# A ring of six expert rows in place of eight, and two query pieces kept on chip

## The chip, the cores and the metric

The kernel runs on one core of one Trainium2 chip. The metric is the device time of one launch in microseconds (us): the median of the runs shown. Beside the time there is one profiled execution, whose trace gives every instruction on the engines (TensorE, VectorE, ScalarE, GpSimd, and SyncE, which only issues transfers), every transfer, and the TensorE clock that was granted.

## The reference, cut to what matters

One decoder layer over 512 tokens of width 1024, all in float32. Token mixing comes first: an input projection, gated linear attention, stick-breaking attention, an output projection, a LayerNorm. The change touches the second sub-layer, which picks experts for each token and adds up their rows:

```python
qry = (xt @ w_query).reshape(T, PEER_HEADS, 2, PEER_HALF)            # 8 heads, 256 columns each
scores = jnp.einsum('thpc,hpnc->thpn', qry, sub_keys)
s_top, i_top = lax.top_k(scores, PEER_TOPK)                          # 16 of 128, twice
cand = s_top[:, :, 0, :, None] + s_top[:, :, 1, None, :]             # 256 pairs
best, pos = lax.top_k(cand, PEER_TOPK)                               # 16 experts for each head
gate = jax.nn.softmax(best, axis=-1)
u = expert_u[ib]                                                     # 128 rows for each token
h = jax.nn.gelu(jnp.einsum('tkd,td->tk', u, xb), approximate=False)
out = jnp.einsum('tk,tkd->td', gb * h, expert_v[ib])
```

Each token reads 128 rows of u and 128 of v, 1024 floats each, at places that depend on the token. That is 512 x 128 x 8 KB, 536.9 MB in all.

## The kernel before, in words

The 512 tokens go in four blocks of 128, one token to a partition. For a block, one *expert row* is a gather: GpSimd issues an indirect transfer (line 514) that brings 128 rows of 8 KB, u and v of one expert for each token, 1 MB in all. There are 128 such expert rows in a block (`SLOTS`), 512 in the kernel.

They land in a ring of `RING = 8` places of 1 MB each (`rows`; 8 KB on each of 128 partitions), at place n % 8. Two of them are worked off in one *tick* (`GROUP = 2`), 64 ticks in a block:

- `dot` (line 1181): VectorE waits for the landing and forms u . x for each token.
- `weigh` (lines 941 to 951): ScalarE takes the gelu of both, multiplies by the gates and writes each weight as a diagonal 128 x 128 matrix into `diag`.
- `values` (line 740): TensorE multiplies that diagonal with the two halves of v and adds into two PSUM banks. In blocks 0 to 2 a few rows (48 in all) are added by VectorE instead (`add`, line 1194).

The gather for row n waits until row n - 8 has been used, that is, until `values` or `add` has counted it (`v_done`, `add_done`). With eight places, eight rows are either on their way or landed and in work.

The experts of head h of a block must be known before its 16 gathers. This is the *route*: `query` (line 708: eight k-slices of `w_query`, 16 matmul records), two transposes and two score products on TensorE, and the top-16 searches on VectorE. It is spread over the ticks ahead of the head's rows. The 1 MB of `w_query` that a head needs is loaded again in each of the four blocks, by SyncE (line 423), into one of three piece buffers (`wst`, `WST = 3`). The 1 MB pieces of the output projection go through the same three buffers in the same order: when piece n has been used, piece n + 3 is loaded.

During the ticks of block b, token mixing for block b + 1 runs between the expert work (`stick`, `finish`, and `linear` in block 0). All of it is put in one list, `PLAN`, in an order written by `window` and `make_plan`, and every engine walks through that list in order, with semaphores between engines. SyncE walks through it too: an entry for a load waits for its semaphore, and the entries behind it wait with it.

Before the blocks, `opening` computes the input projections. The ring's memory is then used for `w_in` pieces and for x transposed: the latter lies in what are ring places 6 and 7 (columns 12288 to 16383). The first gathers wait for the last projection that reads their place.

Of the kernel before, what the change touches and what calls it, by code (L numbers as in the profile page):

```python
# [25 lines left out]
LOWEST = -3.0e38  # L26
MASKED = -1.0e30

RING = 8
GROUP = 2  # L30
TICKS = SLOTS // GROUP
PIECE = 2048
# [175 lines left out]
def window(b):  # L208

    ticks, early = [[] for _ in range(TICKS)], []  # L210
    pairs = []
    if b:
        pairs += [(1, ("ffn", b - 1)), (1, ("variance2", b - 1)), (2, ("root2", b - 1)), (3, ("normalise2", b - 1)),
                  (3, ("store", b - 1))]
    pairs.append((10 if b else 0, ("acc", b)))
    if b < NB - 1:
        if b == 0:
            more, t = linear()
            more.append((t, ("load_late", 0)))
        else:  # L220
            more, t = [(1, ("load_x", b + 1))], 2
        pairs += more
        more, t1 = stick(b + 1, t)
        last, t2 = finish(b + 1, t1)
        stretch = (X1T_AT - 2 - t) / (t2 - t)
        assert stretch >= 1, (b, t2)
        pairs += [(t + int((at - t) * stretch), step) for at, step in sorted(more + last, key=lambda pair: pair[0])]
        pairs += [(X1T_AT, ("turn_x1", b + 1)), (X1T_AT + 1, ("copy_x1T", b + 1))]
    heads = [(b, h) for h in range(1, PH)] + [(b + 1, 0)] * (b < NB - 1)
    for r, head in enumerate(heads):  # L230
        for i, step in enumerate(ROUTE):
            pairs.append((8 * (r + 1) - QUERY_LEAD + i, (step, head)))
    for at, step in sorted(pairs, key=lambda pair: pair[0]):
        if at >= 0:
            assert at < TICKS
            ticks[at].append(step)
        else:
            early.append((TICKS + at, step))
    return ticks, early
# [23 lines left out]
for _step, _arg in PLAN:  # L263
    _seen[_step] = _seen.get(_step, 0) + 1
    ORD[_step, _arg] = _seen[_step]
PIECES = [_s for _s in PLAN if _s[0] in ("mix", "query")]
PIECE_AT = {_s: _i for _i, _s in enumerate(PIECES)}


def hybrid_layer(nc, x, xT, w_in, w_gate, b_gate, gains, w_out, ln, w_query, keysT, experts, out):  # L270
    ctx = ExitStack()
    with ctx:
# [5 lines left out]

        bank = [ctx.enter_context(nc.psum_tensor(f"bank{i}", [P, 512], F32)) for i in range(8)]

        ring = sb("ring", [P, RING * 2 * D])
        wst = sb("wst", [P, WST * PIECE])
        stick_sb = sb("stick_sb", [P, 6144])
        linear_sb = sb("linear_sb", [P, 7936])
# [3 lines left out]
        ln1 = sb("ln1", [P, 2, D])  # L288
        keys = sb("keys", [P, 2 * PH * NKEYS])
        x1T = sb("x1T", [P, KC, P])  # L290
        diag = sb("diag", [P, RING, P])
        og = sb("og", [P, 512])
        os_ = sb("os", [P, 512])
        ogT = sb("ogT", [P, NB - 1, 4, P])
# [29 lines left out]
        wa = wst[:, 4096:4096 + KC * RANK].rearrange("p (k n) -> p k n", k=KC)  # L324
        wg = wst[0:RANK, 4096 + KC * RANK:4096 + KC * RANK + 2 * P]
        rows = [ring[:, i * 2 * D:(i + 1) * 2 * D] for i in range(RING)]
        piece = [wst[:, i * PIECE:(i + 1) * PIECE] for i in range(WST)]

        qsT = stick_sb[:, 0:2048].rearrange("p (h t) -> p h t", h=4)
# [23 lines left out]
        def wT(n):  # L353
# [21 lines left out]

        head_in = [sem(f"head_in{i}") for i in range(PARTS)]
        w_in_sem = {g: sem(f"w_in_{g}") for g in ("ks", "vs", "qk", "vg", "gg")}
        wa_in, ln1_in, ln2_in, keys_in, gT_in, bg_in = (
            sem(n) for n in ("wa_in", "ln1_in", "ln2_in", "keys_in", "gT_in", "bg_in"))
        x_in = [sem(f"x_in{i}") for i in range(2)]  # L380
        piece_in = [sem(f"piece_in{i}") for i in range(WST)]
        act_steps, dve_steps, pool_steps, made = (sem(n) for n in ("act_steps", "dve_steps", "pool_steps", "made"))
# [20 lines left out]
        @block.sync  # L403
        def _(sp_eng):
            xT_v = xT.rearrange("(k p) t -> p k t", p=P)
            w_v = w_in.rearrange("(k p) n -> p k n", p=P)
            wo_v = w_out.rearrange("(k p) n -> p k n", p=P)
            wq_v = w_query.rearrange("(k p) n -> p k n", p=P)
            x_v = x.rearrange("(b p) d -> b p d", p=P)
            out_v = out.rearrange("(b p) d -> b p d", p=P)  # L410

            def load_w(g):
                sp_eng.dma_start(w_buf[g], w_v[:, :, COLS[g]:COLS[g] + 512]).then_inc(w_in_sem[g], 16)

            def load_piece(i):
                step, (b, j) = PIECES[i]
                if step == "mix":
                    src = wo_v[:, 2 * j:2 * j + 2, :]
                    dst = piece[i % WST].rearrange("p (k n) -> p k n", k=2)
                else:  # L420
                    src = wq_v[:, :, j * QW:(j + 1) * QW]
                    dst = piece[i % WST].rearrange("p (k n) -> p k n", k=KC)
                sp_eng.dma_start(dst, src).then_inc(piece_in[i % WST], 16)

            def load_ln(dst, first, done):
                for i in range(2):
                    row = ln[first + i:first + i + 1, :].rearrange("a d -> (a d)").partition_broadcast(P)
                    sp_eng.dma_start(dst[:, i, :], row).then_inc(done, 16)

            for i in range(PARTS):  # L430
                ks = slice(i * KC // PARTS, (i + 1) * KC // PARTS)
                sp_eng.dma_start(xT_sb[:, ks, :], xT_v[:, ks, :]).then_inc(head_in[i], 16)
                sp_eng.dma_start(w_buf["qs"][:, ks, :], w_v[:, ks, C_QS:C_QS + 512]).then_inc(head_in[i], 16)
            for g in ("ks", "vs", "qk"):
                load_w(g)
            with nc.allow_non_contiguous_dma(reason="16 columns, and gains by channel"):
                sp_eng.dma_start(wa, w_v[:, :, C_A:C_A + RANK]).then_inc(wa_in, 16)
                sp_eng.dma_start(gT[:], gains.rearrange("(k p) -> p k", p=P)).then_inc(gT_in, 16)
            sp_eng.dma_start(wg, w_gate).then_inc(wa_in, 16)
            sp_eng.dma_start(bg[:], b_gate).then_inc(bg_in, 16)  # L440
            sp_eng.wait_ge(proj_done, 4)
            load_w("vg")
            sp_eng.dma_start(keys[:], keysT).then_inc(keys_in, 16)
            sp_eng.dma_start(x_sb[0], x_v[0]).then_inc(x_in[0], 16)
            sp_eng.wait_ge(proj_done, 8)
            load_w("gg")
            sp_eng.wait_ge(proj_done, TILE_AT["qk", 3] + 1)
            load_piece(0)
            load_piece(1)
            sp_eng.wait_ge(u_ready, 2)  # L450
            load_piece(2)
            sp_eng.wait_ge(qk_ready, 1)
            load_ln(ln1, 0, ln1_in)

            for step, arg in PLAN:
                if step in ("mix", "query"):
                    n = PIECE_AT[step, arg]
                    if n + WST < len(PIECES):
                        sp_eng.wait_ge(mixed if step == "mix" else q_done, ORD[step, arg])
                        load_piece(n + WST)  # L460
                elif step == "load_late":
                    sp_eng.wait_ge(gated, ORD["gate", (NB - 1, 0)])
                    sp_eng.wait_ge(go_ready, NB)
                    sp_eng.dma_start(x_sb[1], x_v[1]).then_inc(x_in[1], 16)
                    load_ln(ln2, 2, ln2_in)
                elif step == "load_x":
                    sp_eng.wait_ge(dot_done, (arg - 1) * TICKS)
                    sp_eng.wait_ge(acc_made, arg - 1)
                    sp_eng.dma_start(x_sb[arg % 2], x_v[arg]).then_inc(x_in[arg % 2], 16)
                elif step == "store":  # L470
                    sp_eng.wait_ge(y_ready, arg + 1)
                    sp_eng.dma_start(out_v[arg], acc[:]).then_inc(stored, 16)
            sp_eng.wait_ge(stored, 16 * NB)
# [44 lines left out]
        def _(pe):  # L518
# [176 lines left out]
                mm.then_inc(x1T_done, 1)  # L695

            def query(b, h):
                n = PIECE_AT["query", (b, h)]
                if h == 0:
                    pe.wait_ge(x1T_copied, b + 1)  # L700
                    if b == 0:
                        pe.wait_ge(gla_copied, 1)
                if n >= 0 and (b or h):
                    pe.wait_ge(sc_copied, b * PH + h)
                pe.wait_ge(piece_in[n % WST], 16 * (n // WST + 1))
                wq = piece[n % WST].rearrange("p (k n) -> p k n", k=KC)
                for k in range(KC):
                    mm = t.matmul(bank[ROUTE_BANK][:, 0:QW], x1T[:, k, :], wq[:, k, :], start=k == 0, stop=k == KC - 1)  # L708
                mm.then_inc(q_done, 1)
# [69 lines left out]
        def _(act):  # L779
# [154 lines left out]

            def weigh(g):
                b, i0 = g // TICKS, g % TICKS * GROUP
                s0 = i0 % RING
                act.wait_ge(dot_done, g + 1)
                if g == 0:
                    act.wait_ge(su_ready, 7)  # L940
                st(a.activation(acts[:, s0:s0 + GROUP], dots[:, s0:s0 + GROUP], ACT.Gelu))  # L941
                st.wait()
                for i in range(i0, i0 + GROUP):
                    s, col = i % RING, (b % 2) * SLOTS + i
                    ins = a.activation(wts[:, s:s + 1], acts[:, s:s + 1], ACT.Copy, scale=gates[:, col:col + 1])  # L945
                ins.then_inc(wt_done, 1)
                act.wait_ge(wt_done, g + 1)
                for i in range(i0, i0 + GROUP):
                    s = i % RING
                    if not is_added(b, i):  # L950
                        a.activation(diag[:, s, :], ident[:], ACT.Copy, scale=wts[:, s:s + 1]).then_inc(diag_done, 1)  # L951

# [338 lines left out]
```

## Time and profile before

| | |
|---|---|
| time, median of 3 runs | 1672.43 us (1671.85 to 1673.41) |
| the profiled execution's own time | 1668.21 us |
| its span, first to last instruction | 1666.2 us |
| TensorE matmul busy | 1389.1 us, 83% |
| VectorE busy | 1055.7 us, 63% |
| ScalarE busy | 662.9 us, 40% |
| GpSimd busy | 602.6 us, 36% |
| moved by DMA | 610.16 MB, mean 366 GB/s |
| chain of work that ended last | TensorE 42%, DMA 37%, VectorE 8%, ScalarE 7% |

Busy shares are means over the whole span. The chain is followed back from the last instruction, at each step to what released it. An engine's idle time costs something only if the engine, or what waits for it, sets the end. The DMA share of a stretch is the mean busy share of the core's 16 DMA engines. It is worked out from the packets' times and can come out a little over 1.

### The profile page before, as it was taken

What the parts mean: (1) busy time and instruction counts of PE and PEld (TensorE: products, weight loads), DVE (VectorE), ACT (ScalarE), POOL (GpSimd) and SP (SyncE); (2) the same over time, 40 slices, a digit from 0 to 9 for tenths busy, and PEclk for the clock granted to TensorE, in tenths of its full rate; (3) what the DMA queues carried; (4) which work ended last, traced back from release to release, by engine and by line L of the source; (5) the groups of instructions that cost most, each with busy time, mean ns of one, the idle gap of its engine ahead of it and who ended that gap; (6) DMA issues with size and microseconds to landing.
All of it is one profiled execution on the core that took longest, in us unless ns stands there. A gap on an engine that the chain in (4) does not pass through costs nothing.

```text
span 1666.2 us, 12735 instructions
## 1 busy us (share of the span) xinstructions
PE 1389.1 (83%) x3756; PEld 664.6 (40%) x3756; DVE 1055.7 (63%) x2408; ACT 662.9 (40%) x1713; POOL 602.6 (36%) x529
## 2 busy tenths in 40 slices
PE   8999979898877889988877788898677788788775
PEld 3444445453333344443333334453333343343322
DVE  0003247776766777776777677677877776677654
ACT  0222225763333358633332376543332333333322
POOL 0000014444344444443434433344444343443541
PEclk9999999999899899998988999999888999999999
DMA  8214359999999999999999999899999999999995
GB/s 284 109 58 144 127 189 390 385 415 414 412 411 414 416 421 415 409 416 412 411 417 416 416 415 382 334 404 417 411 413 416 416 408 416 415 422 422 416 423 216
DMA packets 122934, 610.16 MB, mean 366 GB/s; under 512 B 11617, under 2 KB 44401, under 8 KB 57201
## 3 DMA queue, kind: packets, MB, share of 16 engines
q0 software_dynamic: 73728, 536.90, 78.5%
q1 hardware_dynamic: 49136, 72.44, 12.4%
q8 instruction: 30, 0.49, 0.1%
q14 instruction: 40, 0.32, 0.0%
HBM read 607.21 MB, written 2.10 MB: 366 GB/s over the span
## 4 chain that ended last, share of the span: by engine, by line
PE 42%; DMA 37%; DVE 8%; ACT 7%; issue 3%; POOL 3%; SPq 0%; DVEq 0%; POOLq 0%; ACTq 0%
DMA ring<-in_experts_dram,idx 36%; PE bank L740 23%; PE bank L536 5%; PE bank L539 4%; DVE ring L1181 4%; POOL ring L514 3%; PE bank L708 3%; PE bank L682 2%; ACT small L945 1%; ACT diag L951 1%; PE bank L590 1%; PE bank L619 1%; ACT L941 1%; PE bank L603 1%; ACT L834 1%
## 5 line engine op out<-in xcount | busy, mean ns | idle before, releaser
L740 PE MATMUL bank<-ring,diag 128*128 128x512 f32 x1856 | 923.7, 645 | 252.0 <-ACT diag L951 242.9
L514 POOL DMA_INDIRECT ring<-in_experts_dram,idx x512 | 599.7, 1171 | 1033.5 <-PE bank L740 672.9
L740 PEld LDWEIGHTS bank<-ring,diag 128*128 128x128 f32 x1856 | 363.8, 204 | 740.0 <-issue 384.1
L1181 DVE CUSTOM_DVE_ANT_0 ring<-ring,linear_sb 128x1024 f32<-128x1024 f32 x256 | 311.4, 1222 | 199.8 <-DMA ring<-in_experts_dram,idx 199.1
L1181 DVE CUSTOM_DVE_ANT_0 ring<-ring,x_first 128x1024 f32<-128x1024 f32 x256 | 309.9, 1222 | 161.7 <-DMA ring<-in_experts_dram,idx 160.7
L941 ACT ACTIVATE small<-small 128x2 f32<-128x2 f32 x256 | 51.9, 203 | 671.1 <-DVE small L1181 670.0
L951 ACT ACTIVATE diag<-ident,small 128x128 f32<-128x128 f32 x464 | 163.6, 395 | 8.4
L945 ACT ACTIVATE small<-small 128x1 f32<-128x1 f32 x512 | 122.8, 287 | 8.4
L708 PE MATMUL bank<-wst,x1T 128*128 128x256 f32 x512 | 117.6, 383 | 0.5 <-DVE rt L1117 0.5
L708 PEld LDWEIGHTS bank<-wst,x1T 128*128 128x128 f32 x512 | 98.0, 192 | 26.3 <-issue 13.2
L941 ACT ACT_TABLE_LOAD x67 | 86.0, 1283 | 1.2
L539 PE MATMUL bank<-ring 128*128 128x512 f32 x192 | 84.6, 594 | 0.0
L1044 DVE SCALAR_TENSOR_TENSOR sp_sb<-bank,sp_sb 128x512 f32<-128x512 f32 x20 | 13.7, 687 | 80.4 <-ACT sp_sb L839 80.4
L536 PE MATMUL bank<-ring 128*128 128x512 f32 x128 | 57.6, 614 | 6.5 <-DMA ring<-in_w_in_dram 6.5
L1194 DVE SCALAR_TENSOR_TENSOR acc<-ring,small,acc 128x1024 f32<-128x1024 f32 x48 | 61.1, 1274 | 1.6 <-DVE small L1171 1.5
L539 PEld LDWEIGHTS bank<-ring 128*128 128x128 f32 x192 | 35.8, 190 | 43.6 <-issue 43.6
L1181 DVE DVE_READ_ACCUMULATOR2_ANT small<- 128x1 f32 x512 | 42.1, 82 | 0.0
L536 PEld LDWEIGHTS bank<-ring 128*128 128x128 f32 x128 | 25.2, 198 | 38.1 <-issue 31.6
L1125 DVE MAX8 small<-rt 128x8 f32<-128x128 f32 (+1 forms) x96 | 32.6, 339 | 3.3
L925 ACT ACT_TABLE_LOAD x26 | 33.4, 1283 | 0.5
L1120 DVE MAX8 small<-rt 128x8 f32<-128x128 f32 (+1 forms) x96 | 32.2, 335 | 1.2
L834 ACT ACT_TABLE_LOAD x20 | 25.7, 1283 | 17.0 <-PE bank L593 9.5
(157 smaller groups left out, 929.3 us busy)
## 6 DMA issues: line engine op xcount, KB each, us to landing
wst<-in_w_query_dram SPq DMA_DIRECT2D x32, 1024.0 KB, 25.1
wst<-in_w_out_dram SPq DMA_DIRECT2D x16, 1024.0 KB, 11.5
ring<-in_w_in_dram SPq DMA_DIRECT2D x4, 2048.0 KB, 11.8
ring<-in_experts_dram,idx POOLq DMA_INDIRECT x512, 12.8
ring<-in_xT_dram SPq DMA_DIRECT2D x4, 512.0 KB, 6.8
ring<-in_w_in_dram SPq DMA_DIRECT2D x4, 512.0 KB, 7.7
wst<-in_w_in_dram SPq DMA_DIRECT2D x1, 2048.0 KB, 19.9
out_dram<-acc SPq DMA_DIRECT2D x4, 512.0 KB, 8.7
```

Of the source, the lines that this page charges most:

```text
L514: g.indirect_dma_start(rows[s], None, experts, bass.IndirectOffsetOnAxis(ap=idx[:, col:col + 1], axis=0)).then_inc(landed[s], 16)
L536: mm = t.matmul(bk[:], w_buf[g][:, k, j * P:(j + 1) * P], xT_sb[:, k, :], start=k == 0, stop=k == KC - 1)
L539: mm = t.matmul(bk[:], xT_sb[:, k, j * P:(j + 1) * P], w_buf[g][:, k, :], start=k == 0, stop=k == KC - 1)
L708: mm = t.matmul(bank[ROUTE_BANK][:, 0:QW], x1T[:, k, :], wq[:, k, :], start=k == 0, stop=k == KC - 1)
L740: mm = t.matmul(bank[n][:], diag[:, s, :], rows[s][:, D + n * 512:D + (n + 1) * 512], start=i == 0, stop=i == SLOTS - 1, skip_group_check= ...
L834: act.preload_act_table_set("natural_log_exp_and_others")
L925: a.activation(eb, best, ACT.Exp, bias=nbest, accum_out=esum).then_inc(gexp, 1)
L941: st(a.activation(acts[:, s0:s0 + GROUP], dots[:, s0:s0 + GROUP], ACT.Gelu))
L945: ins = a.activation(wts[:, s:s + 1], acts[:, s:s + 1], ACT.Copy, scale=gates[:, col:col + 1])
L951: a.activation(diag[:, s, :], ident[:], ACT.Copy, scale=wts[:, s:s + 1]).then_inc(diag_done, 1)
L1181: ins = v.tensor_tensor_reduce(u, u, x_sb[b % 2], 1.0, 0.0, ALU.mult, ALU.add, dots[:, s:s + 1])
L1194: v.scalar_tensor_tensor(out=acc[:], in0=rows[s][:, D:2 * D], scalar=wts[:, s:s + 1], in1=acc[:], op0=ALU.mult, op1=ALU.add).then_inc(add_ ...
```

## The change

The ring has six places in place of eight. Its memory stays as large as it was; the last quarter now holds the two 1 MB pieces of `w_query` for heads 6 and 7 (`kept`). They are loaded once, by a new plan entry `load_kept` in the first tick of block 0, when the projections no longer need that memory. The queries of heads 6 and 7 read them there in all four blocks. Those eight pieces leave the sequence of pieces that go through `wst` (`PIECES`). The gather for row n now waits for row n - 6. Where `weigh` took the place from the row's number within a block, it now takes it from its number in the kernel, as 128 is not a multiple of six.

```diff
-RING = 8
+RING = 6
+KEPT = (6, 7)
@@ window
     pairs.append((10 if b else 0, ("acc", b)))
+    if b == 0:
+        pairs.append((0, ("load_kept", 0)))
@@
-PIECES = [_s for _s in PLAN if _s[0] in ("mix", "query")]
+PIECES = [_s for _s in PLAN if _s[0] == "mix" or (_s[0] == "query" and _s[1][1] not in KEPT)]
@@ hybrid_layer
-        ring = sb("ring", [P, RING * 2 * D])
+        ring = sb("ring", [P, 8 * 2 * D])
-        diag = sb("diag", [P, RING, P])
+        diag = sb("diag", [P, 8, P])
+        kept = {h: ring[:, 12288 + i * PIECE:12288 + (i + 1) * PIECE] for i, h in enumerate(KEPT)}
@@ SyncE's walk through PLAN
-                if step in ("mix", "query"):
+                if (step, arg) in PIECE_AT:
                     n = PIECE_AT[step, arg]
                     if n + WST < len(PIECES):
                         sp_eng.wait_ge(mixed if step == "mix" else q_done, ORD[step, arg])
                         load_piece(n + WST)
+                elif step == "load_kept":
+                    sp_eng.wait_ge(proj_done, len(TILES))
+                    for h in KEPT:
+                        sp_eng.dma_start(kept[h].rearrange("p (k n) -> p k n", k=KC),
+                                         wq_v[:, :, h * QW:(h + 1) * QW]).then_inc(kept_in, 16)
@@ query, on TensorE
-                pe.wait_ge(piece_in[n % WST], 16 * (n // WST + 1))
-                wq = piece[n % WST].rearrange("p (k n) -> p k n", k=KC)
+                if h in KEPT:
+                    pe.wait_ge(kept_in, 16 * len(KEPT))
+                    wq = kept[h].rearrange("p (k n) -> p k n", k=KC)
+                else:
+                    n = PIECE_AT["query", (b, h)]
+                    pe.wait_ge(piece_in[n % WST], 16 * (n // WST + 1))
+                    wq = piece[n % WST].rearrange("p (k n) -> p k n", k=KC)
@@ weigh, on ScalarE
-                s0 = i0 % RING
+                s0 = (b * SLOTS + i0) % RING
-                    s, col = i % RING, (b % 2) * SLOTS + i
+                    s, col = (b * SLOTS + i) % RING, (b % 2) * SLOTS + i
-                    s = i % RING
+                    s = (b * SLOTS + i) % RING
```

## Rows read from the trace of the kernel before

**Rows 1.** The page, the span in 40 slices: DMA busy, in tenths.

```profile
DMA  8214359999999999999999999899999999999995
```

**Rows 2.** The waits: engine, line waited for by whom: us in total, times, longest.

```profile
POOL ring L514 <- PE bank L740: 672.9, 369, 19.1
...
DVE ring L1181 <- DMA ring<-in_experts_dram,idx: 359.8, 299, 3.5
```

**Rows 3.** The page, DMA queues: packets, MB, share of 16 engines' span.

```profile
q0 software_dynamic: 73728, 536.90, 78.5%
q1 hardware_dynamic: 49136, 72.44, 12.4%
```

**Rows 4.** Busy us by engine in stretches; last three: clock, DMA share, GB/s.

```profile
200.00:240.00 40.00, 33.76 (x124) 18.87 (x122) 8.59 (x30) 4.79 (x7) 4.95 (x6) 0.91 0.54 203
280.00:320.00 40.00, 34.41 (x129) 18.46 (x127) 33.28 (x75) 27.50 (x63) 17.65 (x14) 1.00 1.00 392
640.00:680.00 40.00, 40.00 (x140) 21.88 (x138) 28.84 (x64) 30.88 (x61) 18.68 (x14) 1.00 1.00 403
1040.00:1080.00 40.00, 34.84 (x118) 19.06 (x117) 28.06 (x61) 23.44 (x53) 14.12 (x12) 0.93 0.85 337
960.00:1120.00 160.00, 140.65 (x443) 73.07 (x444) 116.61 (x257) 101.05 (x211) 62.37 (x55) 0.97 0.96 382
1440.00:1600.00 160.00, 131.32 (x321) 59.27 (x322) 112.95 (x275) 57.87 (x182) 70.67 (x63) 0.98 1.01 420
```

**Rows 5.** Gathers, issue to landing: the whole span, 280:320, 960:1120, in this order.

```profile
DMA to landing us min/median/max: 5.5/12.8/17.8
...
DMA to landing us min/median/max: 7.7/9.2/11.1
...
DMA to landing us min/median/max: 5.7/10.5/16.5
```

**Rows 6.** The same, stretches of 80 us in order, 320:400 to 1440:1520.

```profile
DMA to landing us min/median/max: 8.2/10.8/17.7
...
DMA to landing us min/median/max: 12.7/14.8/17.7
...
DMA to landing us min/median/max: 10.4/13.8/16.8
...
DMA to landing us min/median/max: 10.5/12.8/15.9
...
DMA to landing us min/median/max: 7.0/11.3/16.2
...
DMA to landing us min/median/max: 9.5/14.1/17.3
...
DMA to landing us min/median/max: 11.4/14.5/16.8
...
DMA to landing us min/median/max: 11.5/13.4/15.5
...
DMA to landing us min/median/max: 8.3/11.4/14.6
...
DMA to landing us min/median/max: 5.7/9.5/16.5
...
DMA to landing us min/median/max: 10.2/13.5/17.8
...
DMA to landing us min/median/max: 11.5/13.4/15.8
...
DMA to landing us min/median/max: 7.7/13.4/15.7
...
DMA to landing us min/median/max: 11.7/14.2/16.8
...
DMA to landing us min/median/max: 10.7/12.6/14.4
```

**Rows 7.** The issues of SyncE, 225:236: start us, us, what.

```profile
232.09 0.37 SPq L423 DMA_DIRECT2D wst<-in_w_query_dram  x1
```

More of the change, by code:

```diff
@@ L377, in hybrid_layer @@
         w_in_sem = {g: sem(f"w_in_{g}") for g in ("ks", "vs", "qk", "vg", "gg")}
-        wa_in, ln1_in, ln2_in, keys_in, gT_in, bg_in = (
-            sem(n) for n in ("wa_in", "ln1_in", "ln2_in", "keys_in", "gT_in", "bg_in"))
+        kept_in, wa_in, ln1_in, ln2_in, keys_in, gT_in, bg_in = (
+            sem(n) for n in ("kept_in", "wa_in", "ln1_in", "ln2_in", "keys_in", "gT_in", "bg_in"))
         x_in = [sem(f"x_in{i}") for i in range(2)]
@@ L697, in query @@
             def query(b, h):
-                n = PIECE_AT["query", (b, h)]
                 if h == 0:
@@ L702, in query @@
                         pe.wait_ge(gla_copied, 1)
-                if n >= 0 and (b or h):
+                if b or h:
                     pe.wait_ge(sc_copied, b * PH + h)
-                pe.wait_ge(piece_in[n % WST], 16 * (n // WST + 1))
-                wq = piece[n % WST].rearrange("p (k n) -> p k n", k=KC)
+                if h in KEPT:
[5 more added lines that the diff above has]
+                    wq = piece[n % WST].rearrange("p (k n) -> p k n", k=KC)
                 for k in range(KC):
```

## The prediction

> **What bounds the kernel now.** I read the slices of the span first, since they show whether one resource is full all along. After the opening (six slices of 41.7 us) the DMA engines stand at 9 tenths or more in all slices but one and the last [rows 1]. The stretches give the same in finer steps: a share of 1.01 at 420 GB/s at 1440 to 1600 us, and 0.85 in the worst stretch, 1040 to 1080 us [rows 4]. So from about 280 us on the transfers set the pace. The waits fit that, read second: VectorE waits 359.8 us for landings, and GpSimd waits 672.9 us for TensorE to give ring places back [rows 2]. The second wait is the ring at work and costs nothing in itself: while GpSimd waits, gathers issued earlier are still moving.
>
> Third I read how much cover that leaves. A gather takes 12.8 us from issue to landing in the median, but the shortest of the 512 took 5.5 us [rows 5]. The difference is queueing behind other gathers, and that queue is what keeps the DMA engines busy when the consumers are late. So a short time to landing marks a place where the queue nearly ran out.
>
> **The price of a transfer.** Gathers took 78.5% of the span: 0.785 x 1666.2 / 512 = 2.55 us of all 16 DMA engines for each. SyncE's transfers took 12.4% for 72.44 MB: 0.124 x 1666.2 / 72.44 = 2.85 us for a MB, or 2.99 us for a 1 MB query piece (1.049 MB) [rows 3]. The row mixes piece kinds. A piece is worth between a gather's 2.55 us and 3.12 us. The latter comes out when the 16 pieces of the output projection (16.8 MB) are charged at the gathers' rate of 2.44 us for a MB, 41 of the 206.6 us, and the other 55.7 MB carry the rest. I take 2.99, the mean of the queue that they are in.
>
> **Removed.** The 32 query pieces become 24 loads and two that stay. The eight removed (heads 6 and 7 of four blocks) all fell after 280 us, where the DMA share is 1.00. Each saved us is a us of the end there: 8 x 2.99 = 23.9 us (20.4 to 25.0).
>
> **Added: the two kept loads.** On SyncE they stand behind the load that the query of head 1 releases, issued at 232.09 us [rows 7]. The projections that they wait for end earlier, as the gathers of rows 4 to 7 wait for the last of them and are issued before that. So they start at about 232.5 us and need 2 x 2.99 = 6.0 us. The DMA share at 200 to 240 us is 0.54, that is 18 us idle [rows 4], so I cost them at nothing. Without that cover they would cost 6.0 us. Queued behind them on SyncE are only later pieces (their two issues take 0.37 us each, by the row of rows 7), each released by a query that has yet to run. TensorE's new wait, at head 6 of block 0 (tick 32), comes over 100 us after the landing. It does not wait, and nothing queued behind it is late. The other edits (places counted through the kernel in `weigh`, the larger `diag`) leave the number, shapes and order of instructions on ScalarE and TensorE as they are: zero, either way.
>
> **Moved: two gathers less ahead.** Rows 6 and 7 of block 0 were fetched in the idle DMA time before 240 us. With six places they wait for the first release, and their 2 x 2.55 = 5.1 us move into the stretch that is full. I take all of it (0 if TensorE, busy 34.41 of 40 us at 280 to 320 us [rows 4], hides it).
>
> **The ring of six.** Everywhere after that two gathers fewer stand in the queue, and each time to landing shrinks by 5.1 us as long as the DMA engines stay busy. Where a time is too short for that, they run dry. How short can it get? At 640 to 680 us the share is 1.00, and the stretch 640:720 has a shortest time of 7.0 us [rows 4, 6]. At 280 to 320 us it is 1.00 with 7.7 us as the shortest [rows 4, 5]. At 1040 to 1080 us it is 0.85, in a stretch whose shortest is 5.7 us [rows 4, 6]. Nothing lands below 5.5 us. So the least that keeps the engines busy lies between 5.5 and 7.7 us. I take 7.0, the smallest shown with a full share. A stretch then loses what its shortest time falls below 7.0 + 5.1 = 12.1 us. Over the sixteen stretches of 80 us from 320 us [rows 6] (the last row there stands for two), in order: 3.9, 0, 1.7, 1.6, 5.1, 2.6, 0.7, 0.6, 3.8, 6.4, 1.9, 0.6, 4.4, 0.4, 1.4, 1.4. The sum is 36.5 us. With 5.5 us as the least it is 17.9, with 7.7 it is 47.1.
>
> This counts one dip for each stretch, which is low where one delay follows another, and it leaves the consumers as late as they are now, which is high where TensorE's backlog shrinks with the ring. A second reckoning, by the ring's cycle, shows how far that goes. At 1440 to 1600 us there is a gather every 160 / 63 = 2.54 us [rows 4]; eight make 20.3 us, of which 12.6 go to landing [rows 6], so a place is held 7.7 us after its landing. Six make 15.2 us and leave 7.5 us for landing: just enough, no loss. At 960 to 1120 us, where block 3's mixing runs, there is one every 160 / 55 = 2.91 us [rows 4], eight make 23.3 us, 10.5 go to landing [rows 5], and a place is held 12.8 us. Six make 17.5 us and leave 4.7 us, 2.3 too few, in each of 160 / 17.5 = 9 cycles: 21 us against the 3.8 + 6.4 = 10.2 of the dips. If the places stay held that long in all three blocks' mixing, some 3 x 11 = 33 us come on top. I leave that to the range, since a backlog shrinks when fewer rows can pile up.
>
> **The sum.** -23.9 + 5.1 + 36.5 = +17.7 us. On the profiled execution's 1668.2 us (2.0 above its span) that is 1685.9. The median of the runs shown is 1672.4, 4.2 above that execution, so I forecast 1690.1 us.
>
> **The rivals.**
>
> *Six places are enough.* Then the dips cost nothing, and -23.9 + 5.1 = -18.8 us give 1653.6 (1647.4 if a piece is worth 25.0 / 8 us and the opening hides its part). For it: the quiet stretches just fit, and at 280 to 320 us the DMA engines were full at a median of 9.2 us to landing [rows 5]. Against it: the shortest times of 5.7 to 8.3 us in the mixing stretches [rows 6], where two gathers fewer leave almost nothing.
>
> *Two in the queue are enough.* If the engines stay full as long as two gathers are on their way, the least is 2 x 2.55 = 5.1 us, and a stretch loses only below 10.2 us: 2.0 + 3.2 + 0.7 + 1.9 + 4.5 + 2.5 = 14.8 us over the sixteen stretches, the sum is -4.0, and the time 1668.4 us. For it: the shortest landing of 5.5 us lies near [rows 5]. Against it: at 1040 to 1080 us the share fell to 0.85 with such times. The Trainium skill ("DMA: Bandwidth & Descriptors", section "Anatomy of one DMA") puts one transfer at 2.0 us and its bytes over 436 GB/s, by my estimate 4.4 us for 1 MB, so that two in flight would do. No gather of this trace landed so fast; by that figure the dips would come to 10.6 us and the time to 1664.2.
>
> *Mixing bound by the chain.* The places stay held as now, and the ring's cycle of the mixing stretches sets their time: +17.7 + 33 = +50.7, 1723 us. It decides where a place is held longer than six gathers' time less 7 us.
>
> *The saving is hidden.* The change does not do what it says if the transfers are not the limit, so that fewer bytes only make gaps: about 1672 us. A share of 1.00 and more speaks against it [rows 4].
>
> **How the numbers follow.** My forecast has 0.50, six places enough 0.22, two in the queue 0.12, the chain 0.10, hidden 0.06. Slower by over 0.2% (3.3 us, about what a measurement of this kernel tells from no change): 0.45 of the forecast's chance and all of the chain's, 0.55. Faster: six places enough, and 0.09 of two in the queue, 0.31. Same: what is left of these, and hidden, 0.14. The forecast's own range is 1671 (dips 17.9) to 1701 (dips 47.1). To leave out no more than 2 in 10 the whole range goes from 1648, the low end of six places enough, to 1718, most of the way to the chain's 1723.
>
> **What would show it.** Right: SyncE's queue moves 6.3 MB less and the gathers' bytes stay; the median time to landing falls to about 7.7 us; the DMA share falls below 0.97 at and around the three mixing stretches and stays at 1.00 in the quiet end; VectorE's wait for landings grows. Wrong: the share stays at 1.00 everywhere (the first two rivals), or the blocks' mixing grows by more than 10 us each (the chain).

## The result, and the profile after

The changed kernel takes 1750.82 us (1747.78 to 1753.43, 4 runs) against 1672.23 us (four runs of the kernel before, taken beside them): a ratio of 1.0468, 95% interval 1.0449 to 1.0487. It is 78.6 us slower. The direction was forecast, the size (17.7 us, up to 45.6 at the end of the range) was not. The profiled execution took 1749.87 us with a span of 1748.1.

The page of the changed kernel, 40 slices of 43.7 us: DMA busy in tenths, and GB/s moved.

```profile
DMA  8223389999999999999999998999999999999995
GB/s 289 85 72 121 120 293 376 383 384 408 383 379 385 409 384 374 386 410 384 369 364 375 401 398 312 370 375 381 360 363 373 386 375 403 399 379 400 371 396 242
```

The GB/s of the kernel before, in its 40 slices of 41.7 us:

```profile
GB/s 284 109 58 144 127 189 390 385 415 414 412 411 414 416 421 415 409 416 412 411 417 416 416 415 382 334 404 417 411 413 416 416 408 416 415 422 422 416 423 216
```

The DMA row of the changed kernel looks like [rows 1]: full nearly throughout. Its GB/s show the loss: mostly 360 to 410, where the kernel before mostly moved 408 to 423. The busy share did not tell the rate. The queues of the changed kernel say the same (packets, MB, share of 16 engines' span):

```profile
q0 software_dynamic: 73728, 536.90, 77.8%
q1 hardware_dynamic: 42896, 66.15, 10.7%
```

The gathers' packets and bytes are those of [rows 3], but they were busy for 0.778 x 1748.1 = 1360 us in place of 0.785 x 1666.2 = 1308. The same packets took 52 us longer, and that time counts as busy. SyncE's queue moved 6.29 MB less, the six loads saved.

Stretches of the changed kernel: the worst, and its quiet end (us; busy us of TensorE, weight loads, VectorE, ScalarE, GpSimd; clock, DMA share, GB/s).

```profile
1040.00:1120.00 80.00, 66.30 (x217) 35.45 (x216) 51.64 (x114) 48.48 (x100) 27.98 (x24) 0.94 0.88 344
1520.00:1680.00 160.00, 126.63 (x299) 57.16 (x298) 104.51 (x248) 53.53 (x167) 68.57 (x58) 0.94 0.98 385
```

Its gathers, issue to landing: the whole span, then 1520:1680.

```profile
DMA to landing us min/median/max: 5.5/8.7/12.7
...
DMA to landing us min/median/max: 6.9/9.1/11.3
```

In the quiet end the kernel before had 420 GB/s and 12.6 us [rows 4, 6]. No mixing runs there and no piece is loaded, only three queries (10.8 us of TensorE), and still the rate is 385. I had costed that stretch at 2.8 us.

The waits of the changed kernel:

```profile
POOL ring L523 <- PE bank L753: 736.5, 376, 21.6
...
DVE ring L1194 <- DMA ring<-in_experts_dram,idx: 451.3, 337, 4.4
```

VectorE's wait for landings grew by 91.5 us over [rows 2]. It stands ready more often, and the rows come later, so VectorE is not what holds the end. GpSimd's wait for TensorE to give places back grew too, by 63.6 us: the gathers are also issued later.

To see where, I took the landings of rows 0, 64, 120 and so on in the traces and subtracted them (us from the first to the last row named; `ring8_kept`, `ring6` and `mixed6` are experiments below):

```
rows           0-64  64-120 120-192 192-248 248-320 320-376 376-448 448-504
before        214.4   156.5   201.5   158.0   210.8   157.4   192.6   141.0
ring8_kept    218.1   151.2   201.9   151.7   210.6   151.5   189.6   141.0
after         225.3   161.9   211.9   170.0   222.8   170.8   199.8   150.4
ring6         227.9   162.5   214.8   164.5   228.9   169.1   201.5   145.3
mixed6        232.9   155.2   213.8   154.8   227.5   154.7   190.9   141.5
```

Most of the mixing stands beside rows 0-64, 120-192 and 248-320; of the other five groups, three have the second half of the output projection (9.5 us of TensorE each) and two have none. `ring8_kept` saves nearly the same loads and has eight places, so after minus `ring8_kept` is the price of the short ring: 29.3 us in the three mixing groups and 67.8 us in the other five. `ring6` has all the loads of the kernel before, and over that one it loses 44.9 and 37.4 us. So the split is uncertain (one trace of each kernel), but in both a large part of the loss lies outside the mixing.

### The profile page after: what moved, and what is told of

The parts are those of the page before. It is cut to its first block, busy times and chain, and to the rows that moved or that the text cites. A ratio compares the mean times of both kernels' runs of the same rounds, so it can differ in the third digit from the quotient of the medians.

```text
span 1748.1 us, 12729 instructions
## 1 busy us (share of the span) xinstructions
PE 1408.1 (81%) x3756; PEld 669.6 (38%) x3756; DVE 1058.8 (61%) x2408; ACT 663.6 (38%) x1713; POOL 601.8 (34%) x529
## 3 DMA queue, kind: packets, MB, share of 16 engines
q0 software_dynamic: 73728, 536.90, 77.8%
## 4 chain that ended last, share of the span: by engine, by line
PE 42%; DMA 36%; DVE 9%; ACT 7%; issue 4%; POOL 1%; DVEq 0%; SPq 0%; POOLq 0%; ACTq 0%
DMA ring<-in_experts_dram,idx 36%; PE bank L753 24%; PE bank L545 5%; DVE ring L1194 4%; PE bank L548 4%; PE bank L721 4%; ACT small L958 2%; ACT diag L964 1%; PE bank L691 1%; POOL ring L523 1%; PE bank L628 1%; DVE acc L1207 1%; ACT small L954 1%; PE bank L599 1%; ACT L954 1%
## 5 line engine op out<-in xcount | busy, mean ns | idle before, releaser
L753 PE MATMUL bank<-ring,diag 128*128 128x512 f32 x1856 | 942.0, 654 | 314.5 <-ACT diag L964 303.7
L753 PEld LDWEIGHTS bank<-ring,diag 128*128 128x128 f32 x1856 | 368.6, 208 | 815.5 <-ACT diag L964 411.3
L721 PE MATMUL bank<-wst,x1T 128*128 128x256 f32 x384 | 88.7, 385 | 0.5 <-DVE rt L1130 0.5
L721 PEld LDWEIGHTS bank<-wst,x1T 128*128 128x128 f32 x384 | 73.7, 193 | 20.1 <-issue 9.9
```

The source lines that it names most:

```text
L753: mm = t.matmul(bank[n][:], diag[:, s, :], rows[s][:, D + n * 512:D + (n + 1) * 512], start=i == 0, stop=i == SLOTS - 1, skip_group_check= ...
```

## Experiments

Of each edit the lines that matter are shown. Theories at the start: *depth* (the DMA engines need more gathers on their way than the short ring leaves), against *late* (three are enough, and TensorE's late releases run the queue dry, which is the forecast's own mechanism). Beside them stood the question what a removed load is worth.

**The gathers alone, `depth`.** A kernel of gathers with nothing else, in stages (one run):

```diff
+STAGES = [("one", 2), ("one", 3), ("one", 4), ("one", 5), ("one", 6), ("one", 8), ("pair", 4), ("pair", 6)]
+                    if kind == "one" and n - k >= first:
+                        wait(n - k)
+                    if kind == "pair" and j % 2 == 0 and n - k >= first:
+                        wait(n - k)
+                        wait(n - k + 1)
```

> Gathers alone: the rest of the layer is left out, and the output is zeros. Eight stages of 48 gathers of 1 MB; in the first six a gather is issued when the one k before it has landed, with k = 2, 3, 4, 5, 6, 8; in the last two, gathers are issued two at a time when the two that lie 4 (then 6) back have landed, so that on the mean 3 (5) are on their way. Theory 'depth': the transfer engines themselves need more than three gathers on their way, so with k = 3 the rate is about the 380 to 390 GB/s of the changed kernel, and it reaches 420 only at 5 or more. Rival 'late': three are enough (415 GB/s or more at k = 3, and at two by two with 4), and what the changed kernel lost it lost to late releases by TensorE.

Stretches inside the stages one 2, one 3, one 4, one 5, pair 4, pair 6 (us, VectorE, GpSimd, clock, DMA share, GB/s):

```profile
20.00:140.00 120.00, 0.00 (x0) 38.52 (x42) 1.00 0.98 363
160.00:260.00 100.00, 0.00 (x0) 37.79 (x41) 1.00 1.01 419
280.00:380.00 100.00, 0.00 (x0) 37.57 (x40) 1.00 1.01 422
400.00:500.00 100.00, 0.00 (x0) 38.76 (x42) 1.00 1.01 419
780.00:890.00 110.00, 0.00 (x0) 38.05 (x41) 1.00 0.99 388
915.00:1015.00 100.00, 0.00 (x0) 37.57 (x40) 1.00 1.01 422
```

Their times to landing, the first two stages and pair 4:

```profile
DMA to landing us min/median/max: 5.3/5.5/5.7
...
DMA to landing us min/median/max: 7.2/7.2/7.8
...
DMA to landing us min/median/max: 6.7/8.2/9.7
```

Neither theory fits as it stood. Three on their way, each issued when one lands, give 419 GB/s, so *depth* falls. But issued two at a time, with three on the mean, they give 388 at 8.2 us, about the changed kernel's quiet end (385 at 9.1), and nobody releases late here. So *late* does not hold for that either. Two are far too few: 363. A DMA share of 0.98 to 1.01 goes with rates from 363 to 422.

**The saving alone, `skip8`, and the ring alone, `ring6`.** `skip8` leaves out the loads of heads 6 and 7 at eight places. `ring6` has six places and all loads.

```diff
 skip8
+                if h in KEPT:
+                    wq = keys[:].rearrange("p (k n) -> p k n", k=KC)
 ring6
-RING = 8
+RING = 6
+EIGHT = 8
-        diag = sb("diag", [P, RING, P])
+        diag = sb("diag", [P, EIGHT, P])
```

> The saved loads alone: the ring keeps its eight places, and the loads for heads 6 and 7 are left out. Their queries read the tile of sub-keys in place of w_query, so those two heads pick other experts. If the transfers are the limit with eight places, 8 x 2.99 = 24 us go: 1648 us. If a removed load only makes a gap: 1672 us.

> The ring of six alone: all 32 query pieces are loaded as in the kernel before. If a removed load is worth 2.99 us with the ring of six as well, this takes 24 us more than the changed kernel: 1775 us. If with the short ring the loads fall into gaps that the gathers leave anyway, it takes about as long as the changed kernel: 1751 to 1757 us.

`skip8`: 1646.60 us, ratio 0.9852 (0.9825 to 0.9878), 25.1 us less than the kernel before: the 24 that were worked out. `ring6`: 1756.67 us, ratio 1.0527 (1.0485 to 1.0568), only 5.9 us more than the changed kernel, and their ranges overlap. With six places a removed load is worth under 1 us, and the short ring alone costs 85.0 us. The page's GB/s row of `ring6` is as low as the changed kernel's, with the same bytes as before:

```profile
GB/s 289 84 72 121 120 245 380 378 357 419 398 406 378 408 388 372 376 403 385 402 398 396 395 368 327 348 363 394 363 396 387 401 379 402 400 400 405 381 417 248
```

**Seven places, `ring7`.** The same edit as `ring6`, with 7.

> A ring of seven places, all 32 loads. Theory 'depth': the rate falls smoothly with the gathers on their way, so a third or so of the loss of a ring of six with all loads shows here: about 1700 us (1690 to 1715). Rival 'late' by the prediction's dips: with 2.55 us less the shortest landings fall below 7.0 in a few stretches only, 11 us, and one gather less ahead costs 2.6: 1686 us.

1680.03 us, ratio 1.0052 (1.0034 to 1.0071): 8.4 us slower. Neither number was met: the seventh place gives back 76.6 of the 85.0 us. Its quiet end, 1440:1600, and the gathers there:

```profile
1440.00:1600.00 160.00, 129.77 (x324) 58.78 (x323) 111.67 (x271) 56.49 (x177) 64.28 (x63) 0.99 1.01 419
```

```profile
DMA to landing us min/median/max: 8.0/10.4/13.0
```

**One row at a time, `single6`.** The pairs of `depth` have their like in the kernel: `GROUP = 2` works off two rows in a tick, and two places come free one right behind the other.

```diff
-GROUP = 2
+GROUP = 1
-            plan.append(("dots", g))
-            plan += wins[b][0][t]
-            plan += [("weigh", g), ("values", g)]
+            for i, part in enumerate((steps[:half], steps[half:])):
+                g = b * TICKS + 2 * t + i
+                plan.append(("dots", g))
+                plan += part
+                plan += [("weigh", g), ("values", g)]
```

> The changed kernel (ring of six, two kept pieces) with rows worked off one at a time in place of two: a landed row is dotted, weighed and added at once, so places come free one by one. Theory 'pairs', from the gathers alone (418 GB/s with three on their way one by one, 384 two by two): the loss goes and the saving shows, about 1653 us, up to 1670 if the 256 more gelus cost something on the way. Rival 'held': what counts is how long a place is held after its landing in all; that hardly changes, so 1735 to 1755 us.

1708.73 us, ratio 1.0221 (1.0185 to 1.0258): 42 us back, which lies between the two. Two stretches of `single6`, one beside mixing and the quiet end:

```profile
640.00:720.00 80.00, 73.26 (x212) 38.57 (x211) 47.52 (x119) 58.94 (x116) 30.69 (x26) 0.91 0.86 337
...
1440.00:1600.00 160.00, 137.61 (x343) 59.88 (x343) 112.57 (x275) 70.73 (x216) 71.92 (x64) 1.00 1.01 417
```

The quiet end has its full rate back, and the stretch beside mixing is worse than the changed kernel's.

**Its price, `single8_kept`, and the saving without the short ring, `ring8_kept`.** Both keep eight places and find room for the two pieces elsewhere:

```diff
-WST = 3
+WST = 2
+        kept = {6: linear_sb[:, 5120:5120 + PIECE], 7: wst[:, 2 * PIECE:3 * PIECE]}
```

> Rows one at a time with a ring of eight, and the two query pieces kept elsewhere (as in ring8_kept). It gives the price of working one at a time by itself. Theory 'pairs': with eight places pairs cost nothing, so this takes as long as ring8_kept, 1651 us, or a little more for the 256 more gelus. Rival: working one at a time is faster in itself, and this beats ring8_kept by 10 us or more.

> The saving without the short ring: eight places, the piece of head 7 kept in the third of the three piece buffers (two are left for all other pieces), that of head 6 kept in memory of the linear attention, which is free after its last block, loaded then. Seven loads fewer in the full stretch: 7 x 2.99 = 21 us less than the kernel before, 1651 us. If two piece buffers are too few, TensorE waits for pieces and it takes 1660 us or more.

`ring8_kept`: 1651.11 us, ratio 0.9879 (0.9862 to 0.9895), the 1651 that was worked out. It beats both kernels. `single8_kept`: 1677.11 us, ratio 1.0043 (1.0020 to 1.0066). So working one at a time costs 26 us by itself, and neither side of that expectation held. By the landings it loses 16.0, 6.7 and 11.4 us in the three mixing groups against `ring8_kept`, and within 1 us in the other five.

**One at a time only away from the mixing, `mixed6`.**

```diff
+        for _rows in ([(_m,), (_m + 1,)] if _b == SEQ // P - 1 or _t >= ONE_FROM else [(_m, _m + 1)]):
```

> The changed kernel with rows worked off one at a time only where no mixing runs beside them: from tick 36 of blocks 0 to 2 on, and in block 3; elsewhere in pairs. Theory 'pairs': those 296 rows fall from the 2.7 to 3.05 us between landings of the changed kernel to the 2.5 to 2.7 of ring8_kept, worth some 68 us: 1683 us, and what is left over ring8_kept (32 us) is the mixing stretches' late releases. Rival: if the loss of the changed kernel lies in the mixing stretches, less than 25 us go: 1725 us or more.

1701.00 us, ratio 1.0173 (1.0156 to 1.0190): 50 us back of the 68 expected. In the table above the five groups outside the mixing come to 12.0 us over `ring8_kept`, from 67.8: some 56 recovered. The three mixing groups rose, from 29.3 to 43.5 us over it, which the expectation did not have and no run here explains. The quiet end of `mixed6` and its gathers:

```profile
1440.00:1600.00 160.00, 137.49 (x344) 59.98 (x343) 112.74 (x275) 70.83 (x216) 71.81 (x65) 1.00 1.01 418
```

```profile
DMA to landing us min/median/max: 7.0/10.1/12.2
```

**Evenly spaced, or more of them: `single5` and `half_values6`.** One at a time also holds a place for a shorter time (from landing to the next gather's issue 5.3 us in the mean for rows 448-504 of `mixed6`, 7.3 in the changed kernel), so more gathers are on their way. `single5` is `single6` with five places. `half_values6` is the changed kernel with one half of each v row; the other half of the sum is left out:

```diff
-                    for n in range(2):
+                    for n in range(1):
```

> single6 with five places, read in its quiet end (the last 200 us before the tail, no mixing, no query). Working one at a time also shortens the time that a place is held (7.3 us in the changed kernel, 5.3 in single6 and mixed6), so the mean on their way rises from 3.3 to 3.9 beside coming one by one. With five places the mean falls to about (5 x 2.5 - 5.3) / 2.5 = 2.9, one by one. Theory 'one by one': three evenly spaced are enough, the quiet end stays at 410 GB/s or more. Rival 'mean number': with fewer on their way than in the changed kernel (385 GB/s there) it is as slow or slower, 385 or less. The whole time is longer than single6's 1709 in both, as the mixing stretches lose more.

> The changed kernel, in pairs, with only the first of the two halves of v multiplied and added by TensorE (the second half of the sum is left out), read in its quiet end. Places come free in pairs still, closer together (0.9 in place of 1.7 us), but are held one to two us less, so the mean on their way rises to 3.7 or more. Theory 'one by one': pairs still leave two on their way at the low point, the quiet end gains little, 395 GB/s or less. Rival 'mean number': 410 or more, as in single6 with 3.9.

`single5` takes 1793.44 us and `half_values6` 1710.94 (one run each). Quiet end of `single5`, stretch and gathers:

```profile
1560.00:1720.00 160.00, 126.74 (x298) 53.95 (x298) 103.47 (x255) 64.82 (x196) 66.75 (x58) 0.97 0.97 378
```

```profile
DMA to landing us min/median/max: 5.8/8.1/10.8
```

Quiet end of `half_values6`:

```profile
1470.00:1630.00 160.00, 96.83 (x193) 41.48 (x192) 109.69 (x267) 56.38 (x177) 74.25 (x62) 0.81 1.00 407
```

```profile
DMA to landing us min/median/max: 6.9/8.9/11.3
```

One by one is not enough: with five places the rate is 378. In pairs with a shorter hold it is 407, between the two expectations. The number on its way is the median time to landing over the time for 1.049 MB at the stretch's rate. For `ring6` it comes from these lines of its quiet end:

```profile
1520.00:1680.00 160.00, 126.50 (x310) 56.90 (x309) 108.92 (x266) 55.85 (x176) 71.88 (x62) 0.98 0.99 395
```

```profile
DMA to landing us min/median/max: 6.9/8.5/10.3
```

In the order of that number, the quiet ends are:

| kernel | places, released | on their way | GB/s |
|---|---|---|---|
| single5 | 5, one | 2.9 | 378 |
| ring6 | 6, two | 3.2 | 395 |
| after | 6, two | 3.3 | 385 |
| half_values6 | 6, two | 3.5 | 407 |
| single6, mixed6 | 6, one | 4.0 | 417, 418 |
| ring7 | 7, two | 4.2 | 419 |
| before | 8, two | 5.0 | 420 |

On the whole the rate rises with the number on their way and is flat from four on, whether places come free by ones or by twos. `ring6` and the changed kernel differ by 10 GB/s where both do the same work, so steps of that size between the short rings mean little. The number is itself worked out from the rate, so the table alone proves no cause; but the kernel before, `ring7` and `ring6` have the same loads and differ in the places alone: 420, 419 and 395. And `single5`, by ones, is as slow as the changed kernel, while `ring7`, by twos, is at the full rate. That speaks for the number and against the spacing as the main cause in the kernel, though `depth` shows that spacing alone can cost as much at three.

Why the kernel needs four where gathers issued exactly at each landing need three is not settled. Moments with few gathers do not explain it: counted by issues and landings, two or fewer were on their way in 9% of the changed kernel's quiet end and in 10% of the stage of `depth` with three, which had 419 GB/s. Pairs are one unevenness; GpSimd's issues, which took 0.94 to 1.97 us each at 1610 to 1640 us of the changed kernel, may be another. The rows differ too: `depth` reads them at a fixed stride, the kernel where the tokens send it. No run separated these.

**Seven places and kept pieces, `ring7_kept1` and `ring7_kept3`.** One piece in the eighth place; then three (`kept = {5: ring[:, 7 * PIECE:8 * PIECE], 6: ..., 7: ...}`, two piece buffers).

> A ring of seven and one kept piece (head 7) in the eighth place. If with seven places the transfers are the limit nearly everywhere, four removed loads are worth 4 x 2.99 = 12 us: 1680 - 12 = 1668 us. If they are worth as little as with six places (6 us for eight): 1677 us.

> A ring of seven with three kept pieces (head 5 in the eighth place, 6 and 7 as in ring8_kept). If the seven places hold the rate as with one kept piece, the seven more removed loads come on top of ring7_kept1: 1668 - 21 = 1647 us, a little under ring8_kept's 1651. If seven places without the loads' slack begin to run dry, the loads are worth less: 1655 us or more.

`ring7_kept1`: 1667.87 us, ratio 0.9981 (0.9969 to 0.9993), as worked out: at seven places a removed load has its full worth. `ring7_kept3`: 1654.91 us, ratio 0.9902 (0.9881 to 0.9923): seven more loads gave 13.0 us in place of 21. It does not beat `ring8_kept`.

## Why the prediction was wrong, point by point

- **The price of a piece, 2.99 us, was right with eight places.** 25.1 us for eight in `skip8`, 20.0 for seven in `ring8_kept` where 20.9 were worked out.
- **"Each saved us is a us of the end" failed.** It held for a full queue. With six places the rate no longer hangs on the bytes, and eight loads gave 5.9 us (`ring6` against the changed kernel), not 23.9. I had taken the saving from the kernel before and the loss from the kernel after, as if the first would survive the second.
- **The kept loads are hidden, as forecast.** They landed by 243.6 us, and the first query that reads them ran at 428.7 us without waiting. They were issued where the step put them; SyncE's row of the changed kernel, 225:245, behind the load of [rows 7]:

```profile
232.62 1.20 SPq L468 DMA_DIRECT2D ring<-in_w_query_dram  x2
```

- **The opening's 5.1 us came about right**: row 8 landed at 255.3 us in the changed kernel and in `ring6`, at 249.6 in the kernel before, 5.7 us earlier.
- **The dips, 36.5 us, were mis-sized: this is the step that failed.** The short ring alone cost 85.0 us in `ring6`, 79.9 without the opening's 5.1: 43.4 too few. With the 18.0 us that the saving fell short, that is the whole miss of 60.9 us within a us. The first error is in "the least that keeps the engines busy lies between 5.5 and 7.7 us". I took a DMA share of 1.00 for a full rate. The column beside it said otherwise in the same rows [rows 4]: 392 GB/s at 280 to 320 us and 403 at 640 to 680, against 420 in the quiet end. A share of 1.00 against 1.01 was already 4 to 7% of the rate. In the quiet ends of this kernel the full rate came with a median of 10.1 us or more to landing. The second error is that each stretch was charged for its shortest landing alone, which I had called low. With the short ring the rate is lower all along: the two stretches of the quiet end were charged 2.8 us, and rows 448-504 alone took 9.4 us longer than before.
- **"Just enough, no loss" in the quiet end failed.** I worked out that six places leave 7.5 us for landing. They landed in 9.1 us, and the rate fell by 8%. The ring's cycle itself held: 9.1 us to land and 7.3 held make 16.4 for six gathers, 2.73 each in place of 2.54. That 7.5 us are enough to land in at the full rate was assumed.
- **What I held for the place of the loss was wrong in part.** The forecast put 23.4 of the 36.5 us into stretches mostly beside the mixing and 13.1 into the others. Outside it the table has 37.4 us (`ring6` over the kernel before) or 67.8 (the changed kernel over `ring8_kept`), three to five times as much. A minimum over 80 us shows where the queue nearly ran dry; it does not show that the rate is already lower wherever few gathers are queued.
- **The backlog shrank, as I assumed.** A place near rows 248-320 was held 10.1 us in the mean, 12.0 before, so the rival with the chain (1723 us) was nearest in time but not by its mechanism. In rows 448-504 it was not held shorter: 7.2 us before, 7.3 after.
- **Two in the queue are not enough.** 363 GB/s in `depth`. By the Trainium skill ("DMA: Bandwidth & Descriptors", section "Anatomy of one DMA") one such transfer would take 4.4 us, an estimate from its fit. With two on their way the shortest took 5.3 us; none ran alone, so the 4.4 us are not tested here. What I took from them, that two in flight would do, differs from the 363 GB/s, and the measurement decides.
- **The signs that I named**: SyncE's queue 6.3 MB less, right. The share below 0.97 beside the mixing, right in the stretch shown (0.88). At 1.00 in the quiet end: 0.98, wrong. Median to landing 8.7 us, not 7.7. VectorE's wait, up by 91.5 us, right. The sign for the chain was met as well: the three mixing groups took 10.9, 10.4 and 11.9 us longer than before.

## What to carry to other kernels

When a ring feeds from a stream that is full, count how many transfers are on their way (time to landing over time for one) and how many the change leaves; read the rate in GB/s at places of the trace where as few are on their way, not the busy share. A saving of bytes is worth its price only while the queue stays full, so look first for memory that does not come out of the queue's depth: here a third piece buffer and memory that another stage had finished with gave 20 us, where giving up two places of the ring turned nearly the same saving into a loss of 79. And the step is steep: seven places cost 8 us, six cost 85.

## What the runs showed of the hardware

The DMA busy share did not tell a full rate from one that is 8 to 14% lower: 0.98 at 363 GB/s and 1.01 at 422 in `depth`, 0.98 at 385 in the changed kernel. The same 73728 packets counted 52 us more busy time when fewer were queued. Gathers of 1 MB in 8 KB rows reached 419 GB/s with three on their way when each was issued at a landing, and 388 with three on the mean when they were issued by twos.
